# Row gathers of the smallest program: every second one waits for the row just ahead of it

**Profiler page.** How to read it: one execution, slowest core, us unless ns; L and a number is a source line. 1 busy time by engine, 2 the same in 40 slices (tenths; PEclk the granted TensorE clock), 3 DMA queues, 4 the chain that set the end, 5 groups by cost and what they waited for, 6 DMA issues and landing times.

```text
span 448.5 us, 9392 instructions; the slowest of 8 cores (425.7 to 448.5 us)
## 1 busy us (share of the span) xinstructions
PE 350.0 (78%) x3826; PEld 164.2 (37%) x3826; DVE 300.8 (67%) x655; ACT 149.6 (33%) x330; POOL 125.4 (28%) x144
## 2 busy tenths in 40 slices
PE   6999978989789879988998888307767757775755
PEld 2445433448656445645655443101111101011111
DVE  2798868986694479646653279999965565655653
ACT  4479696443456646522130111311100000000001
POOL 1890000001149444000000007705763444340000
PEclk9999999998899989999999988958995675657666
DMA  6917533309134152685399909999999999999992
GB/s 208 327 50 239 165 114 97 121 20 334 46 96 128 19 187 83 217 245 177 96 277 304 353 9 331 365 399 409 396 388 403 424 399 397 405 415 407 406 399 79
DMA packets 23172, 111.40 MB, mean 248 GB/s; under 512 B 2768, under 2 KB 3152, under 8 KB 15184
## 3 DMA queue, kind: packets, MB, share of 16 engines
q0 software_dynamic: 9504, 67.11, 37.7%
q1 hardware_dynamic: 13200, 43.37, 29.9%
q10 hardware_dynamic: 416, 0.23, 0.2%
HBM read 110.24 MB, written 0.26 MB: 246 GB/s over the span
## 4 chain that ended last, share of the span: by engine, by line
PE 36%; DMA 27%; DVE 22%; ACT 7%; issue 6%; POOL 1%; SPq 1%; DVEq 0%; ACTq 0%
DMA arena<-in_peer_uv_dram,arena 25%; PE ps L775 5%; PE ps L634 4%; PE ps L1935 3%; DVE arena L1419 2%; PE ps L755 2%; PE ps L912 2%; PE ps L843 2%; PE ps L899 2%; PE ps L922 2%; PE ps L1115 2%; PE ps L1148 2%; POOL arena L2092 1%; DMA arena<-in_xT_dram 1%; ACT arena L1168 1%
## 5 line engine op out<-in xcount | busy, mean ns | idle before, releaser
L1935 PE MATMUL ps<-arena 128*64 128x512 f32 x256 | 98.7, 863 | 60.4 <-DVE arena L2060 60.4
L2067 DVE CUSTOM_DVE_ANT_0 arena<-arena 128x1024 f32<-128x1024 f32 x64 | 78.4, 1225 | 47.6 <-DMA arena<-in_peer_uv_dram,arena 47.4
L2092 POOL DMA_INDIRECT arena<-in_peer_uv_dram,arena x62 | 64.9, 1047 | 156.0 <-DVE arena L2016 95.1
L1935 PEld LDWEIGHTS ps<-arena 128*64 128x64 f32 x256 | 18.7, 173 | 140.3 <-issue 140.3
L1978 ACT ACTIVATE arena<-arena 128x1 f32<-128x1 f32 x64 | 13.0, 203 | 128.9 <-DVE arena L2067 128.9
L1787 POOL TENSOR_TENSOR arena<-arena,consts 128x512 f32<-128x512 f32 x20 | 26.1, 1321 | 105.3 <-PE ps L683 73.1
L634 PE MATMUL ps<-arena 128*128 128x65 f16 (+2 forms) x408 | 50.3, 281 | 5.4 <-DVE arena L1419 5.2
L634 PEld LDWEIGHTS ps<-arena 128*128 128x128 f16 (+1 forms) x408 | 25.8, 98 | 32.3 <-issue 8.1
L1419 DVE SCALAR_TENSOR_TENSOR arena<-arena 128x1024 f16<-128x1024 f32 (+1 forms) x18 | 21.1, 1172 | 9.5 <-ACT arena L1168 9.5
L775 PEld LDWEIGHTS ps<-arena 64*64 64x64 f32 x1152 | 20.2, 138 | 19.3 <-issue 14.1
L775 PE MATMUL ps<-arena 64*64 64x64 f32 x1152 | 23.4, 226 | 4.3 <-issue 4.2
(11 more groups left out here) (334 smaller groups left out, 554.9 us busy)
## 6 DMA issues: line engine op xcount, KB each, us to landing
arena<-in_w_in_dram SPq DMA_DIRECT2D x18, 512.0 KB, 4.9
arena<-in_w_gate_dram SPq DMA_DIRECT2D x16, 512.0 KB, 6.3
arena<-in_w_q_dram SPq DMA_DIRECT2D x16, 512.0 KB, 13.4
arena<-in_w_out_dram SPq DMA_DIRECT2D x8, 512.0 KB, 5.2
arena<-in_xT_dram SPq DMA_DIRECT2D x4, 512.0 KB, 6.5
arena<-in_mla_w_o_dram SPq DMA_DIRECT2D x4, 512.0 KB, 6.6
arena<-in_rw_w_o_dram SPq DMA_DIRECT2D x4, 512.0 KB, 8.5
arena<-in_peer_uv_dram,arena POOLq DMA_INDIRECT x66, 36.9
```

Source lines behind the costliest of these rows:

```text
L1935: last = pe.matmul(ps[HALF[b], 5 + b], weights[:, j % 4], rows[s][:, D + b * T:D + (b + 1) * T], start=False, stop=j == PICKS - 1)
L2067: dve.tensor_tensor_reduce(junk, rows[s][:, 0:D], xrep, 1.0, 0.0, ALU.mult, ALU.add, dots[:, j:j + 1]).then_inc(dot_done, 1)
L2092: pool.indirect_dma_start(rows[s], None, io["peer_uv"], bass.IndirectOffsetOnAxis(ap=index[:, j:j + 1], axis=0)).then_inc(row_ld[s], 16)
```

**Timings so far.**

| | us |
|---|---|
| median of 3 runs | 455.01 (454.63 to 461.57) |
| the profiled execution's own time | 449.85 |
| its span, slowest core (core 0) | 448.5 |
| PE / DVE / ACT / GpSimd busy on core 0 | 350.0 / 300.8 / 149.6 / 125.4 |
| software DMA queue (the gathers), core 0 | 67.11 MB, 37.7% of 16 engines' span |
| software DMA queue, core 1 | 67.11 MB, 49.1% of 16 engines' span |
| GpSimd's gather line waiting for a landing DMA, core 1 | 139.0, in 40 waits |
| VectorE's dot line waiting for a landing DMA, core 1 / core 0 | 114.2 / 47.4 |

**Reference program.**

```python
h = h + mixed @ w_out                       # RWKV-7 and attention branches, gated
hn = rms_norm(h, norm2_w)
q = (hn @ peer_w_query)                     # 8 heads, 2 sides of 128
s_top, i_top = top_k(q . sub_keys, 16)      # per side, out of 128 keys
best_s, best_pos = top_k(all 16 * 16 sums, 16)
expert_idx, gates = ..., softmax(best_s)    # 8 * 16 = 128 experts of 16384 for each token
u = peer_u[expert_idx]                      # rows of 1024 floats
act = gelu(einsum("td,ted->te", hn, u))
y = einsum("te,ted->td", gates * act, peer_v[expert_idx])
out = h + y
```

**Modification.** In the program with a window of 128 tokens (`k.window == P`), for rows j = 33, 35, ..., 61 (`PICKS` is 64, `WHOLE` 62), the gather of row j waits until row j - 1 has landed, where it waited for row j - 2. All other rows, programs and instructions stay as they were.

```diff
             if in_flight and j >= NROWS:
-                landing, at_least = row_slot(j - in_flight)
+                alone = k.window == P and PICKS // 2 <= j < WHOLE and j % 2 == 1
+                landing, at_least = row_slot(j - (1 if alone else in_flight))
                 pool.wait_ge(row_ld[landing], at_least)
             if j < WHOLE:
                 pool.indirect_dma_start(rows[s], None, io["peer_uv"], bass.IndirectOffsetOnAxis(ap=index[:, j:j + 1], axis=0)).then_inc(row_ld[s], 16)
```

**Predicted.** The slowest core bounds the time: core 0 at 448.5 us before, core 1 after. Core 1's 433 us plus 37 us from some 15 pairs at about 2.5 us each gave 470 us, range 455 to 480.

**Outcome.** Slower: a run takes 5.5% more time than it did.

| | before | after |
|---|---|---|
| device time, median | 455.28 us (454.63 to 461.57, 4 runs) | 477.77 us (474.37 to 480.72, 4 runs) |
| ratio | | 1.0552, 95% interval 1.0488 to 1.0616 |
| profiled execution, time / span | 449.85 / 448.5 us | 480.72 / 479.4 us |
| slowest core | 0 | 1 |
| core 1: first dot of the stretch to the last (rows 32 to 61) | 299.7 to 416.3, 116.6 us | 304.3 to 462.2, 157.9 us |

The kernel is about 5% slower, and the end has gone over from the program with 512 tokens to the one with 128. The ratio, 5.5%, is formed from the fast executions alone (in a slow one the cores of one die run longer, at a lower granted clock); the quotient of the two medians is 1.049. The starts of the dots (VectorE, L2067) are the measure from here on: on cores 1 and 5 a dot starts when its row has landed.

The account below looks back on a forecast made before the run.

Parts of the forecast that it names:

- The changed wait makes pairs and runs the queue empty ahead of each: Gathers of cores 1 and 5: an odd row waits, the even one follows at once; the queue empties before each pair.
- Two rows take 10.6 us where 7.9 were needed: Cost of a gather pair: 0.7 us to first issue, 1.6 to the second, 8.3 of flight; 10.6 us, against 7.9.
- the strongest way to the other side: Pair flight only 5.8 us, a pair 8.1, core 1 near 436, core 0 last, time 453 us; within 2%: 0.29.
- 15 pairs give up about 2.5 us each, 37 us: Core 1's changed waits: some 15 pairs each lose about 2.5 us, 37 us in all, beyond its 15.1 us of slack.
- Core 1 ends near 470: End of core 1: near 470 us in place of 433, with core 5 near 466, past core 0's 448.5.
- Core 0 gains 2 us: Core 0, 512 tokens: its partner reads less, but it moves gathers nearly as fast as ever; allowed a 2 us gain.

**Why the prediction had the mechanism and fell short in size.**

The main cause: each of the fifteen changed waits lets the gather queue of a core with 128 tokens run empty, so that the issue and the flight of the next gather are no longer hidden under another one. That costs 2.8 us for each wait. Before the change a turn of issue and flight took 8.0 us and two rows landed in it; after it two rows take 0.7 us to the first issue, 1.6 us to the second and 8.4 us of flight, 10.8 in all. On core 1 the 29 rows from row 32 to row 61 ("the stretch") took 157.9 us in place of 116.6 (+41.3 us), on core 5 158.1 in place of 115.1. These cores had 15 and 19 us to spare, and the rest is the loss: 477.77 us in place of 455.28.

- "The changed wait makes pairs and runs the queue empty ahead of each": right. The trace after the change has two gathers 1.57 us apart every 10.8 us. With the pairs kept but one row left under way beneath them (the even row waits for the row three ahead), the stretch took 115.0 us and the kernel 453.45 us against 451.35, so it is the empty queue and not the pairing that costs. Fifteen waits on rows in a run, with no pairs, cost 48 us and brought the kernel to 483.06 us.
- "Two rows take 10.6 us where 7.9 were needed": close. The 14 pairs took 151.2 us, 10.8 each, where the same rows took 8.0 for two. The flight of the second gather, 8.3 us, came from two gathers at the start of the phase, and the second of a pair flew 8.1 to 8.9 us on core 1. That they agree is in part luck: those two were not a pair but the first of nineteen sent in a run, 1.2 us apart, and core 0 moved 237 GB/s then in place of the 391 beside the pairs. The shortest flight in the trace (5.8 us), on which the strongest way to the other side stood, is one from before core 0 began to gather. Even with the other cores' gathers cut to small ones the pair still took about 9.9 us in the mean, and the changed wait still cost 44.2 us, so it was never near the 8.1 us of that case.
- "15 pairs give up about 2.5 us each, 37 us": here the sum went wrong, and this is the first of the two steps that failed. 10.6 less 7.9 is 2.7, and fifteen of those are 40.5 us; the forecast rounded down, and the trace has 41.3, 2.8 us each. That moves core 1 from the forecast's 470 us to 474.
- "Core 1 ends near 470", taken as the time of the kernel: the second step that failed. Core 1 ended at 479.4 us in the profiled execution: besides the 4 us of the rounding, that execution was 4.6 us late before the first changed wait (row 32's dot at 304.3 against 299.7), and 433.4 + 41.3 + 4.6 is 479.3. Over the four executions core 1 ended between 471.9 and 479.4 us, in the median at 474.1, and core 5 between 472.1 and 478.7. The change put both at the end, and the later one counts; its median is 476.4. The forecast took one core of one execution, with nothing for that, and did not add the time beyond the span (1.35 us). So 470 was low by 8 us: 4 from the rounding, 2 from the later of two cores, 1.35 from the time beyond the span. The median of 477.77 us lies inside the range of 455 to 480; the ratio of 1.0552, put on the 455.01 us that was known, gives 480.1 and lies just above it, so the range was too tight at the top.
- "Core 0 gains 2 us": wrong in sign, and without weight for the end. Less traffic of the partner did not help, since it came in bursts: run on one chip with the kernel before, the cores with 512 tokens ended 3.8 and 3.7 us later (457.4 and 459.2 us against 453.6 and 455.5). The rates show the burst by itself: between 340 and 400 us core 0 moved 407 GB/s beside 262 on core 1 before the change, and 392 beside 264 when core 1 read as much but in pairs; with the changed wait it was 391 beside 208. With one row at a time on core 1 it was 421 beside 134, and cores 0 and 4 ended 3.7 and 4.8 us earlier than before the change. A smaller part of core 0's loss lies in its last rows (1.3 of the 3.7 us by which rows 32 to 61 took longer), where core 1 now gathers on and before the change came to its end. Why two gathers close together slow the partner was not tested.
- The 12 us by which core 0 was later in the first two profiles are not all the change's: its first gather went out 8.9 us later (276.9 against 268.0 us), ahead of all that the change touches.

What a page says on this: the Trainium skill, "DMA: Bandwidth & Descriptors", section "Anatomy of one DMA — SWDGE (gpsimd) path", gives a DMA issued by GpSimd a fixed part of about 2 us, most of it the receipt at the end, and a part that grows with the bytes. The trace agrees that there is a large part beside the moving of data: a 1 MB row flew 5.9 us with the other cores nearly silent, while core 0, with many under way, lands such a row every 2.6 us (75.7 us for 29 rows). By that difference the part is up to 3.3 us here (an estimate), counted from the start of the issue; a second gather of the same core was under way meanwhile, so some of it may be sharing.

The Trainium skill, "HBM Reference", section "Specifications (TRN2)", says that the two cores of a pair share their memory's bandwidth, that a core streaming alone reaches about 425 GB/s, and that each gets about 358 when both stream. The traces agree as far as they go: core 0 rose from 407 to 421 GB/s when core 1 took 134 in place of 262, while cores 2 and 3 stayed where they were. They also show the share to be uneven where core 1 is held to two gathers at a time (407 and 262 GB/s together), and that it depends on how the partner's requests are bunched, since 208 GB/s in pairs left core 0 with 391.

**What to carry to other kernels.**

Where a transfer is throttled by waiting for an earlier one, look first at whether the queue can run empty: with one row at a time a row took a whole turn of 7.5 us, with a second one under way 4.0 us, and each time that the queue ran empty cost about 3 us. Price such a wait as (turn on an empty queue, from a row of the trace where the queue was empty) less (what the rows take now), times the count, and set it against the slack of the core that waits; here 5 waits fitted into the slack and 15 did not. Do not round the price before it is multiplied. Where two cores come to the end together, allow for the later of them. If the point of a throttle is to give a neighbour its bandwidth, look at how the transfers are bunched too: the neighbour's rate fell by 15 GB/s when the same amount came in pairs.

**What was not expected of the hardware.**

- Two gathers sent 1.57 us apart onto the queue slow the partner core, although fewer bytes are read beside it: core 0 moved 391 GB/s while core 1 read 208 GB/s in pairs, and 407 while it read 262 evenly. Beside 264 GB/s in pairs it was 392, so the amount in pairs made no difference.
- With one 1 MB gather under way at a time core 1 read 134 GB/s, with two 262 GB/s, and 314 with two and the other cores nearly silent; the flight with two under way went from 7.2 to 5.9 us as they fell silent.
- The cost of an emptied queue hardly depended on that: 41.3 us for fifteen waits with all cores gathering, 44.2 us with the others nearly silent. The shorter flight took about 0.9 us off a pair and the same off two rows with the old wait (10.8 to 9.9, and 8.0 to 7.1 us), so their difference stayed.
